# Filter spectra and token turning exchange places in the first stage of a one-core transformer layer

## The diff under test

The first quarter of the spectra starts at unit 6 where it started at unit 15, and the other three follow ten units apart as before. The three layers of the filter network move to units 0, 2 and 4. The tables for them (`window`, `dft`) are loaded after units 3 and 5; the rows of `x` are loaded after unit 13 and those of `ctx` after unit 17, where they were loaded after units 3 and 6. `x` and `ctx` are turned at units 48 to 55 and evicted at 50 to 57 (before: turned at 4 to 12, evicted at 7 to 15), and the squares of the rows are taken at 24 to 33. `xin` now lies in the memory of `y_res`; `yin` shares memory with buffers of the filter network, so its load waits for the last sine.

```diff
-SPEC_FIRST, SPEC_EVERY = 15, 10
+SPEC_FIRST, SPEC_EVERY = 6, 10
...
+        xin = y_res[:].rearrange("p k c -> p (k c)").rearrange("p (a d) -> p a d", a=TB)
+        yin = sb("yin", [P, TB, D], scope=first)
...
-            for g in range(4):
+            for g in range(ADA_UNITS):
                 load_wide(sy, g)
-            sy.dma_start(xin[:], i["x"][0].rearrange("(a p) d -> p a d", p=P)).then_inc(x_in, 16)
-            for g in range(4, 7):
-                load_wide(sy, g)
-            sy.dma_start(yin[:], i["ctx"][0].rearrange("(a p) d -> p a d", p=P)).then_inc(y_in, 16)
-            load_wide(sy, 7)
-            sy.dma_start(window[:].rearrange("p a c -> p (a c)"), i["t_window"]).then_inc(window_in, 16)
-            load_wide(sy, 8)
-            load_wide(sy, 9)
-            sy.dma_start(dft[:], i["t_dft"]).then_inc(dft_in, 16)
-            for g in range(10, ADA_UNITS):
-                load_wide(sy, g)
+                if g == 3:
+                    sy.dma_start(window[:].rearrange("p a c -> p (a c)"), i["t_window"]).then_inc(window_in, 16)
+                if g == 5:
+                    sy.dma_start(dft[:], i["t_dft"]).then_inc(dft_in, 16)
+                if g == 13:
+                    sy.dma_start(xin, i["x"][0].rearrange("(a p) d -> p a d", p=P)).then_inc(x_in, 16)
+                if g == 17:
+                    sy.wait_ge(fm_sin, 3)
+                    sy.dma_start(yin[:], i["ctx"][0].rearrange("(a p) d -> p a d", p=P)).then_inc(y_in, 16)
...
-        LAYER_AT, ANGLES_AT, SINE_AT = (2, 7, 11), (4, 8, 12), (7, 11, 15)
-        TOKENS_AT, EVICT_AT = (4, 5, 6, 7, 9, 10, 11, 12), (7, 8, 9, 10, 12, 13, 14, 15)
-        SQUARES_AT, SUM_AT, ROOT_AT, DIAG_AT, NORM_AT, SPREAD_AT = (6, 7, 8, 9, 14, 15, 16, 17), 20, 22, 26, 34, 37
-        ROW_AT, TURN_AT, TAKE_AT = (18, 34, 50), (20, 43, 55), (24, 46, 58)
-        L1_AT, INVERSE_AT = (27, 38, 48, 59), (31, 42, 52, 63)
+        LAYER_AT, ANGLES_AT, SINE_AT = (0, 2, 4), (0, 2, 4), (1, 3, 5)
+        TOKENS_AT, EVICT_AT = (48, 49, 50, 51, 52, 53, 54, 55), (50, 51, 52, 53, 54, 55, 56, 57)
+        SQUARES_AT, SUM_AT, ROOT_AT, DIAG_AT, NORM_AT, SPREAD_AT = (24, 25, 26, 27, 30, 31, 32, 33), 35, 36, 38, 44, 46
+        ROW_AT, TURN_AT, TAKE_AT = (18, 34, 50), (24, 36, 55), (27, 38, 58)
+        L1_AT, INVERSE_AT = (18, 29, 39, 49), (22, 33, 42, 52)
```

More of the change, by code:

```diff
@@ L201, in build @@
         fout = sb("fout", [FILT_ORDER, 2, 512], scope=first)
-        hid = [sb(f"hid{n}", [FILT_ORDER, SEQ], scope=first) for n in range(3)]
-        ang = [sb(f"ang{n}", [FILT_ORDER, SEQ], scope=first) for n in range(4)]
+        hid2 = sb("hid2", [FILT_ORDER, SEQ], scope=first)
         row_sum = states[0:4, 0:2].rearrange("p a n c -> p (a n c)")
[L205 to L208, removed]
         taps = sb("taps", [P, TB, 2, 512], scope=first)
@@ L213, in build @@
         spec_out = sb("spec_out", [P, 5, 512], scope=first)
+        mlp = ExitStack()
+        hid = [sb(f"hid{n}", [FILT_ORDER, SEQ], scope=mlp) for n in range(2)] + [hid2]
+        ang = [sb(f"ang{n}", [FILT_ORDER, SEQ], scope=mlp) for n in range(4)]
+        mlp.close()
+        xin = y_res[:].rearrange("p k c -> p (k c)").rearrange("p (a d) -> p a d", a=TB)
+        yin = sb("yin", [P, TB, D], scope=first)
         ada_even = [states[:, 2 * t:2 * t + 2].rearrange("p a n c -> p (a n c)") for t in range(2)]
@@ L1177, in tokens @@
                     pe.wait_ge(tr_out, g - 3)
+                else:
+                    pe.wait_ge(fs_taps, 16)
+                    pe.wait_ge(fs_out, 20)
                 for k in range(2):
@@ L1203, in to_columns @@
                     pe.wait_ge(c_split, 2)
[L1204 to L1207, removed]
+                pe.wait_ge(fs_inv, (2, 4, 8, 8)[nth])
+                pe.wait_ge(ada_out, nth + 1)
                 for b in range(HALF // P):
@@ L1215, in raw_taps @@
                     pe.wait_ge(fm_sin, 3)
-                    pe.wait_ge(tr_out, 16)
                 else:
@@ L1226, in l1_norm @@
                 pe.wait_ge(fs_asum, 2 * q + 2)
-                if q == 1:
+                if q == 3:
                     pe.wait_ge(n1["rstd"], 2)
-                else:
-                    pe.wait_ge(ada_out, (2, 0, 3, 4)[q])
+                elif q:
+                    pe.wait_ge(ada_out, q + 1)
                 for blk in range(4):
@@ L1259, in _ @@
                 if o == NORM_AT:
-                    pe.wait_ge(fs_inv, 2)
+                    pe.wait_ge(fs_inv, 6)
                     pe.wait_ge(n1["sum"], 5)
@@ L1923, in window_taps @@
                     ve.wait_ge(window_in, 16)
-                    ve.wait_ge(n1["sq"], 8)
                 elif a == 0:
@@ L2019, in _ @@
                     ve.wait_ge(n1["rstd"], 2)
+                    ve.wait_ge(tr_out, 16)
                     scaled1(0)
```

## The computation

```python
mx = split(silu(c) @ ada_w[l] + ada_b[l], N_MOD)
mc = split(silu(c_ctx) @ ada_w[l] + ada_b[l], N_MOD)
x = x + 0.5 * mx[2] * _swiglu(_modulate(_rmsnorm(x, norm_ffn1[l]), mx[0], mx[1]), w1, w3, w2)
y = y + 0.5 * mc[2] * _swiglu(_modulate(_rmsnorm(y, norm_ffn1[l]), mc[0], mc[1]), w1, w3, w2)
# filter spectra: 3 layers of sin(freq * (h @ w + b)), then w_out, window, l1 norm
h = (hid @ w_out).reshape(n, 2, 2, HY_WIDTH) * window
filt = concatenate([h_fwd, 0, h_bwd[::-1]]) / l1
spec = jnp.fft.rfft(filt, axis=0)
```

## The kernel as it stood

| | before |
|---|---|
| median of 3 runs | 3157.07 us (3149.46 to 3161.75) |
| profiled execution, its own time | 3148.1 us |
| its span | 3146.1 us |
| TensorE matmul busy | 3079.1 us, 98% |
| VectorE busy | 2165.7 us, 69% |
| ScalarE busy | 1259.5 us, 40% |
| DMA, mean over the span | 179 GB/s |

### Profiler output for the unedited kernel

How to read it: one execution, slowest core, us unless ns; L and a number is a source line. 1 busy time by engine, 2 the same in 40 slices (tenths; PEclk the granted TensorE clock), 3 DMA queues, 4 the chain that set the end, 5 groups by cost and what they waited for, 6 DMA issues and landing times. The chain is left out here.

```text
span 3146.1 us, 46058 instructions
## 1 busy us (share of the span) xinstructions
PE 3079.1 (98%) x17134; PEld 2639.3 (84%) x17134; DVE 2165.7 (69%) x2944; ACT 1259.5 (40%) x1680; POOL 185.0 (6%) x218
## 2 busy tenths in 40 slices
PE   6999999999999999999999999999999999999998
PEld 3368888888888888888879999999998888888888
DVE  5786676766767776774377767776666767677766
ACT  6642222222222222222237777753334444444444
POOL 1000000000000000000030033330000000000002
PEclk8999999999999999999999999999999999999999
DMA  8866464544638567583324555455545666666664
GB/s 310 272 193 193 145 196 134 173 159 140 202 120 282 192 223 254 177 280 100 100 76 155 165 174 153 150 162 168 157 148 157 186 193 190 189 187 187 193 188 141
DMA packets 438981, 563.31 MB, mean 179 GB/s; under 512 B 17919, under 2 KB 395128, under 8 KB 437960
## 3 DMA queue, kind: packets, MB, share of 16 engines
q1 hardware_dynamic: 432272, 545.80, 54.7%
q0 software_dynamic: 2816, 9.43, 0.9%
q10 hardware_dynamic: 3768, 6.37, 0.6%
HBM read 553.14 MB, written 8.39 MB: 178 GB/s over the span
## 5 line engine op out<-in xcount | busy, mean ns | idle before, releaser
L390 ACT ACTIVATE w_hi<-raw 128x1024 fp32r<-128x1024 f32 x736 | 776.9, 1058 | 1466.0 <-PE bank L407 1150.3
L395 DVE TENSOR_TENSOR w_lo<-raw,w_hi 128x1024 fp32r<-128x1024 f32 x736 | 911.8, 1241 | 622.2 <-ACT w_hi L390 621.5
L405 PE MATMUL bank<-h_hi,w_hi 128*128 128x512 f32 x1472 | 575.3, 391 | 1.1 <-issue 1.0
L406 PE MATMUL bank<-h_lo,w_hi 128*128 128x512 f32 x1472 | 574.2, 390 | 0.0
L407 PE MATMUL bank<-h_hi,w_lo 128*128 128x512 f32 x1472 | 574.1, 390 | 0.0
L411 PE MATMUL bank<-h,w_hi 128*128 128x512 f32 x1408 | 491.2, 395 | 6.2 <-DVE h L495 3.9
L412 PE MATMUL bank<-h,w_lo 128*128 128x256 f32 x1408 | 391.1, 278 | 0.0
L634 DVE SCALAR_TENSOR_TENSOR states<-ada_raw,silu_c,states 128x1024 f32<-128x1024 f32 x300 | 375.6, 1279 | 2.3
L405 PEld LDWEIGHTS bank<-h_hi,w_hi 128*128 128x128 f32 x1472 | 277.4, 188 | 60.3 <-issue 2.7
L406 PEld LDWEIGHTS bank<-h_lo,w_hi 128*128 128x128 f32 x1472 | 277.4, 188 | 57.9 <-issue 0.2
L407 PEld LDWEIGHTS bank<-h_hi,w_lo 128*128 128x128 f32 x1472 | 277.1, 188 | 57.7
(11 more groups left out here) (333 smaller groups left out, 4241.4 us busy)
## 6 DMA issues: line engine op xcount, KB each, us to landing
raw<-in_ffn_w_dram SPq DMA_DIRECT2D x528, 512.0 KB, 3.6
ada_raw<-in_ada_w_dram SPq DMA_DIRECT2D x256, 512.0 KB, 4.5
raw<-in_w_in_dram SPq DMA_DIRECT2D x176, 512.0 KB, 3.8
raw<-in_ada_w_dram SPq DMA_DIRECT2D x32, 512.0 KB, 5.1
raw<-in_w_out_dram SPq DMA_DIRECT2D x32, 512.0 KB, 3.6
spec<-spec_spill POOLq DMA_DIRECT2D x8, 768.0 KB, 5.0
spec_spill<-spec_out ACTq DMA_DIRECT2D x4, 1280.0 KB, 7.0
xin<-in_x_dram SPq DMA_DIRECT2D x1, 2048.0 KB, 13.9
```

The costliest lines, as they stand in the source:

```text
L390: nc.scalar.activation(w_hi[un.slot(j)][:], raw[un.slot(j)][:], ACT.Copy).then_inc(hi_done, 1)
L395: nc.vector.tensor_tensor(w_lo[un.slot(j)][:], raw[un.slot(j)][:], w_hi[un.slot(j)][:].bitcast(F32), ALU.subtract).then_inc(lo_done, 1)
L405: nc.tensor.matmul(o, w_hi[slot][:, c0:c0 + P], hi, start=start, stop=False, skip_group_check=True)
L406: nc.tensor.matmul(o, w_hi[slot][:, c0:c0 + P], lo, start=False, stop=False, skip_group_check=True)
```

## A guess before measuring

The prediction took DMA to bound the first stage from about 20 to 40 us, with TensorE waiting 13.4 us for late loads to 60 us. Sum: 13.4 - 5, about 8 us off 3157, giving 3149 us, range 3136 to 3163.

## Measured

New time over old: 1.0052, so slower.

| | before | after |
|---|---|---|
| median | 3156.61 us (3143.09 to 3162.02, 20 runs) | 3172.39 us (3155.28 to 3176.03, 20 runs) |
| ratio | | 1.0052, 95% interval 1.0038 to 1.0065 |
| first matmul of the first feed-forward starts at | 180.1 us | 189.3 us |
| first matmul of the second feed-forward starts at | 2392.3 us | 2402.4 us |

The change made the kernel slower by about 16 us (12 to 20); 3172.39 us lies outside the predicted 3136 to 3163. Executions of both kernels fall into two groups some 12 us apart, and the two profiled ones come from different groups (the second feed-forward, which the change does not touch, took 716.3 us before and 730.8 us after), so stretches are compared here and not whole spans.

A forecast was written before the change was run, and what follows sets the result against it.

The forecast's parts named there:

- Where the time is decided: First stage alone; behind it TensorE works without a break, so the end moves as much as the first feed-forward's start.
- The cost of the early layers: Units 0 to 5: three filter layers chained through three in-order engines bring back some 5 us as waits.
- The gain from the exchange: Stretch to 60 us: token loads leave, spectra fill early gaps in place of turning; at most 13.4 us of TensorE waiting goes.
- Turning late: Units 48 to 55: turning's 5.1 + 4.9 us of TensorE is moved, not removed, replacing a quarter of spectra that ends earlier.
- The way to slower: First stage: late turning costs 10 us of TensorE plus evictions, early layers stall like the loads; about 3174 us, slower 0.09.

## Afterwards

### Why the prediction was wrong

The main cause of the measured loss: the change packs the three filter layers into units 0 to 5, and the order of the engines' queues makes each layer and two weight units wait for each other in one chain of 9.7 us. Moving the layers alone, in the kernel before, started the first feed-forward 7.8 us later (187.9 us for 180.1) and cost a ratio of 1.0038; keeping the whole change and only putting the layers' pieces in other places of the queues gave all 9.2 us back (180.1 us, ratio 1.000).

- **Where the time is decided: right.** The prediction said that behind the first stage TensorE works without a break, so that the end moves as the start of the first feed-forward does. With the change it starts 9.2 us late (189.3 us for 180.1), and the second feed-forward 10.1 us late. With the layers alone moved, 7.8 us at the first feed-forward were 9.9 at the end of the profiled execution (3156.0 us for 3146.1). For the whole change the executions give 16 us, 12 to 20; what stands between 10 and 16 is not accounted for by the traces.
- **The cost of the early layers: the step that failed.** It was estimated at "some 5 us" that come back as waits at units 0 to 5, and 13.4 came back. With the network left out of the changed kernel, the first feed-forward started at 172.0 us for 189.3, so the network costs 17.3 us there; left out of the kernel before, it saved 3.9 (176.2 for 180.1; the executions do not show that gain, at a ratio of 1.0005, 0.9987 to 1.0024). The estimate took the layers as a short chain beside the units. In the trace they are in series with them: ScalarE has the sine ahead of rounding the next unit, and TensorE has the next layer behind that unit, so angles, two subtractions, the sine, a rounding, a unit's matmuls and the next layer run one after the other. All of it could have been read from the unit numbers in the diff and the durations before: angles 2.8 us, two subtractions of 1.2, the sine 0.4, rounding 1.05, a unit's matmuls 1.65 and a layer's 1.1, together 9.4. The Trainium skill, in "TensorE: Matmul & The Clock Gate", section "Architectural detail: the array is 16× 32×32, not 1× 128×128", calls the queues of ScalarE and VectorE strictly first in, first out; the trace agrees, with the rounding of unit 1 starting at 19.31 us, right behind the sine of 18.99, while ScalarE had been idle for 9.93 us before.
- **The wait for the network's own loads: not in the sum.** With the first layer ahead of unit 0, TensorE waited 9.7 us for the network's small loads and started the layer at 13.76 us. In the kernel before the layer started at 13.50 us too, but at unit 2. Of the 19.7 us that unit 5 was later than without the network (39.8 for 20.1), 7.5 were there at unit 0 (16.2 for 8.7), and the chain added 12.2 on the way to unit 5. With the layers' pieces in other places the chain was gone: unit 5 followed unit 0 by 11.2 us (11.4 without the network, 23.6 with the change). The late start was not: unit 0 began at 18.3 us, and the first feed-forward at 180.1, 8.1 us later than without the network. That run was level with the kernel before because this 8.1 hid the 4.2 us that the exchange gains and the 3.9 that the network cost in the kernel before. That most of the 8.1 is this wait is likely but not shown: no run took the wait away alone.
- **Loads running ahead made up for little.** From 15.8 us at unit 5 (39.8 for 24.0) the lag behind the kernel before fell to 9.2 at the feed-forward. During the stall the buffers did fill (DMA share 0.36 from 30 to 40 us), and no wait of ScalarE for a load of weight units was left from 10 to 60 us. But of the 19.7 us that the network cost at unit 5, 17.3 were still there at the feed-forward. More came back only with the layers moved alone in the kernel before, which had waited 12.5 us for loads: 15.9 us were lost at unit 5 there (39.9 for 24.0) and 7.8 at the feed-forward.
- **The gain from the exchange: right in sign, too large.** The prediction let TensorE's whole early wait of 13.4 us go. Without the network in either kernel, the exchange was 4.2 us ahead (172.0 us for 176.2), and TensorE still waited 11.3 us for weight units from 10 to 60 us, for 15.5 without the exchange. The two token loads were to be spent "later, where units run slower than DMA could feed them". They were issued at 21.75 and 35.86 us in the changed kernel without the network, while DMA was at a full share until 60 us, and ScalarE waited 10.2 us for loads there (8.4 + 1.8) where the kernel before without the network waited 13.3 (9.8 + 3.5): a few weight units later was too little to move them out of a stretch that lasted until 60 us. With the network they went out at 41.44 and 55.03 us, since the stall held them up as well.
- **Turning late: no cost seen.** It was said to move work and not to add any. From unit 48 to unit 58 the changed kernel took 21.4 us with the turning (153.8 to 175.2) and the kernel before 24.3 us with the last quarter of the spectra (141.2 to 165.5).
- **The way to slower** (about 3174 us) had half of the reason: the early layers did stall the stage, while late turning showed no cost. That its size came out near 3172 is luck: its 17 us were not added up, and 10 of them were to be turning.

In one sum, at the start of the first feed-forward, from one profiled execution of each kernel: the network costs 3.9 us in the kernel before (180.1 - 176.2), where its pieces lie under waits for loads, and 17.3 us in the changed one (189.3 - 172.0). That is 13.4 us lost, less 4.2 us won by the exchange: 9.2 us. The prediction had 5 lost and 13.4 won; that 13.4 stands in both sums is chance.

### What to carry to other kernels

When a chain of small dependent steps is moved among larger pieces on in-order engines, write down the order of each queue and walk one round of it: a step that stands ahead of the next unit on one engine and behind it on another puts the units in series with the chain, and the cost is the sum of both. Spreading such a chain under waits for loads made it nearly free here (3.9 us for three layers), packing it cost 17.3, and another order of the same pieces brought that down to 8.1, level with the kernel before, with no less work. Look as well for the time at which the chain's own first load lands: a step put ahead of that time holds up all that stands behind it on its engine. Before a load is counted as moved to where DMA has room, find the time at which it will be issued there, not only its place in the list.

### What the runs showed of the hardware that had not been expected

TensorE's granted clock was at its lower level (1.2 of 2.4 GHz) at other places once the order of work changed. From 63 to 73 us it was granted 0.50 before, behind 10 us in which TensorE was busy for 5.58, and 1.00 in the change, behind 10 us with 9.49 busy. From 20 to 30 us it was granted 0.50 in the change without the network and 1.00 in the change, though TensorE had been busy for 6.29 of the 10 us before in the one and only for 2.94 in the other. The run at the lower level there was also the one that reached the first feed-forward soonest of all six (172.0 us). What the clock cost in the first stage is not shown: no run separates it from the waits.
